# Reordering the preparation ahead of the first attention layer of a two-layer trunk

### Which function is being tuned?

```python
cond = jax.nn.silu(c)
for i in range(DEPTH):                       # DEPTH = 2
    ada = cond @ w_ada[i] + b_ada[i]
    shift, scale, gate = jnp.split(ada[:, None, :], 3, axis=-1)
    h = rms_norm(x, g_pre[i]) * (1.0 + scale) + shift
    u = h @ w_in[i]
    mix_in, z = u[..., :3 * BRANCH_WIDTH], u[..., 3 * BRANCH_WIDTH:]
    if i % N_MIXERS == 0:
        y = stick_breaking_attention(mix_in)
    else:
        j = i // N_MIXERS
        y = diff_attention(mix_in, diff_lambda[j], diff_subln[j], diff_lambda_init(i))
    y = (y * jax.nn.silu(z)) @ w_out[i]
    x = x + gate * rms_norm(y, g_post[i])
# in diff_attention:
lam_full = jnp.exp(jnp.sum(lamf[0] * lamf[1])) - jnp.exp(jnp.sum(lamf[2] * lamf[3])) + lam_init
```

### What does the change do?

Part 2 of the adaLN product also becomes a row on TensorE; the two rows are computed between the transposes (row 0 in two halves around tile 2, row 1 after tile 7), and parts 1 and 3 stay on VectorE. 24 matmuls of a zeroed bf16 tile run on TensorE ahead of the first transpose and 12 behind it. Lambda's products come after the last modulation, its exponent and the sums after it in the second layer. ScalarE squares two tiles ahead of the sigmoid, squares tiles 4 to 7 first and then scales them itself, and loads a table set before phase 1. GpSimd's subtraction for the weights goes in four pieces. q and k of a unit are multiplied in turn in phases 0 and 1 and in the first half of phase 2. The packing on VectorE goes q0, k0, k1, q1, and ScalarE splits the z weights after all six packings.

```diff
...
     LOW = KT // 2
-    LINKS = 3 * 2 + 3
+    LINKS = 3 * 2
     T = ((0, 1), (6, 7), (0, 1), (6, 7), (6, 7), (4, 1), (6, 7), (4, 1))
+    WARM = (24, 12)
     ACC = ((3, 4), (0, 1), (6, 7))
...
+        self.warm = sb("p_warm", [P, self.PIECE], BF16, 204.125)
-        self.lam_sums = sb("p_lam_sums", [P, 4], F32, 127.5)
+        self.lam_sums = m["lam"][:, 4:8]
...
             pool.wait_ge(self.proj.hi_done, done(kind))
-            nc.gpsimd.tensor_tensor(self.w_lo[kind][:, :, :], self.w_raw[kind][:, :, :],
-                                    self.w_hi[kind][:, :, :].bitcast(F32), ALU.subtract).then_inc(self.proj.lo_done, 1)
+            for k in range(0, KT, 2):
+                ins = nc.gpsimd.tensor_tensor(self.w_lo[kind][:, k:k + 2, :], self.w_raw[kind][:, k:k + 2, :],
+                                              self.w_hi[kind][:, k:k + 2, :].bitcast(F32), ALU.subtract)
+            ins.then_inc(self.proj.lo_done, 1)
 
...
         act.preload_act_table_set("sigmoid_and_others")
-        act.wait_ge(self.vec_turned, 1)
-        nc.scalar.activation(self.cond_sig[:, :], self.vec_t[:, 0:KT], ACT.Sigmoid).then_inc(self.cond_sig_done, 1)
-        act.wait_ge(self.lam_sum, 2)
-        nc.scalar.activation(self.lam_sums[:, 2:4], self.lam_sums[:, 0:2], ACT.Exp).then_inc(self.lam_exp, 1)
-
-        def statistics(t):
+
+        def square(t):
             act.wait_ge(self.loaded[t], 16)
+            act.wait_ge(self.squares, t)
             nc.scalar.activation(self.junk[:, :], self.xt[t][:, :], ACT.Square,
                                  accum_out=st[:, 4 * t:4 * t + 1]).then_inc(self.squares, 1)
+
+        def root(t):
             act.wait_ge(self.mean_done, t + 1)
...
                                  ACT.Sqrt).then_inc(self.root_done, 1)
+
+        def scale(t):
+            act.wait_ge(self.rstd_done, t + 1)
+            nc.scalar.activation(self.xt[t][:, :], self.xt[t][:, :], ACT.Copy,
+                                 scale=st[:, 4 * t + 3:4 * t + 4]).then_inc(self.scaled, 1)
 
...
             nc.scalar.activation(m["y"][:, 0:4, t * P:(t + 1) * P], t4, ACT.Copy).then_inc(self.left_kept, 1)
+
+        def keep_row(n):
+            act.wait_ge(self.row_done, n + 1)
+            nc.scalar.activation(self.ada_row[:, :], self.row[0:1, :], ACT.Copy).then_inc(self.row_kept, 1)
 
...
 
-        for t in range(4):
-            statistics(t)
-            if t:
-                keep_left(t - 1)
+        square(0)
+        square(1)
+        act.wait_ge(self.vec_turned, 1)
+        nc.scalar.activation(self.cond_sig[:, :], self.vec_t[:, 0:KT], ACT.Sigmoid).then_inc(self.cond_sig_done, 1)
+        root(0)
+        root(1)
+        for t in range(2, 4):
+            square(t)
+            root(t)
+            keep_left(t - 2)
+        keep_left(2)
         keep_left(3)
-        act.wait_ge(self.row_done, 1)
-        nc.scalar.activation(self.ada_row[:, :], self.row[0:1, :], ACT.Copy).then_inc(self.row_kept, 1)
+        keep_row(0)
         weights_hi(0, self.proj.loaded[0])
...
         for t in range(4, NT):
-            statistics(t)
+            square(t)
+        for t in range(4, NT):
+            root(t)
+            scale(t)
             if t > 4:
                 keep_left(t - 1)
+        act.preload_act_table_set("sigmoid_and_others")
         keep_left(NT - 1)
...
         weights_hi(2, self.v_loaded)
+        keep_row(1)
         act.wait_ge(self.chain, 6)
...
         nc, m, st = self.nc, self.m, self.m["stat"]
-        lam_init = 0.8 - 0.6 * math.exp(-0.3 * 1)
 
...
             nc.vector.reciprocal(st[:, 4 * t + 3:4 * t + 4], st[:, 4 * t + 2:4 * t + 3]).then_inc(self.rstd_done, 1)
+            if t >= 4:
+                return
             dve.wait_ge(self.rstd_done, t + 1)
...
 
-        def accumulate(i):
-            n = i - 1
-            acc, first = self.acc[n % 2], self.OPS * n
-            if n == 2:
-                dve.wait_ge(self.cols_done, 1)
+        def accumulate(n):
+            acc, i, first = self.acc[n], 2 * n + 1, self.OPS * n
             for k in range(KT):
...
             of_scale = slice(KT + batch * self.LOW, KT + (batch + 1) * self.LOW)
-            dve.wait_ge(self.cols_done, 2 * batch + 1)
+            dve.wait_ge(self.cols_done, 2 * batch + 2)
             link(nc.vector.tensor_tensor(m["add_col"][0][:, ks], self.cols[:, ks], m["ada_cols"][:, 0, ks], ALU.add))
...
 
+        nc.vector.memset(self.warm[:, :], 0.0).then_inc(self.warm_set, 1)
         dve.wait_ge(self.cond_sig_done, 1)
...
                                 ).then_inc(self.cond_done, 1)
+        for t in range(2):
+            normalise(t)
         rows = [self.vec_t[:, at:at + n] for at, n in self.ROWS]
...
         nc.vector.tensor_copy(m["lam"][:, 1:2], rows[4])
-        dve.wait_ge(self.lam_loaded, 16)
-        for j in range(2):
-            nc.vector.tensor_tensor_reduce(out=self.lam_prod[:, j, :], in0=self.lam_in[:, 2 * j, :],
-                                           in1=self.lam_in[:, 2 * j + 1, :], scale=1.0, scalar=0.0,
-                                           op0=ALU.mult, op1=ALU.add,
-                                           accum_out=self.lam_sums[:, j:j + 1]).then_inc(self.lam_sum, 1)
-        for t in range(4):
+        for t in range(2, 4):
             normalise(t)
-            if t:
-                keep_right(t - 1)
+            keep_right(t - 2)
+        keep_right(2)
         keep_right(3)
-        accumulate(1)
+        accumulate(0)
         columns(0)
...
         modulate(1)
-        accumulate(2)
-        accumulate(3)
+        accumulate(1)
         columns(1)
         modulate(2)
-        dve.wait_ge(self.lam_exp, 1)
-        link(nc.vector.tensor_tensor(m["lam"][:, 0:1], self.lam_sums[:, 3:4], self.lam_sums[:, 2:3], ALU.subtract))
-        link(nc.vector.tensor_scalar(m["lam"][:, 2:3], m["lam"][:, 0:1], -lam_init, None, ALU.add))
-        link(nc.vector.tensor_scalar(m["lam"][:, 3:4], m["lam"][:, 1:2], 1.0 - lam_init, None, ALU.mult))
+        for r in range(2):
+            nc.vector.memset(m["stick"][r][:, S:S + 1], 1.0).then_inc(self.one_set, 1)
+        dve.wait_ge(self.lam_loaded, 16)
+        for j in range(2):
+            nc.vector.tensor_tensor_reduce(out=self.lam_prod[:, j, :], in0=self.lam_in[:, 2 * j, :],
+                                           in1=self.lam_in[:, 2 * j + 1, :], scale=1.0, scalar=0.0,
+                                           op0=ALU.mult, op1=ALU.add,
+                                           accum_out=self.lam_sums[:, j:j + 1]).then_inc(self.lam_sum, 1)
 
...
 
+        def warm(n):
+            for _ in range(n):
+                nc.tensor.matmul(self.heated[:, :], self.warm[:, 0:P], self.warm[:, :], start=True, stop=True)
+
+        def row(n, h):
+            pe.wait_ge(self.ada_in[2 * n][h], 16)
+            for k in range(h * self.LOW, (h + 1) * self.LOW):
+                mm = nc.tensor.matmul(self.row[0:1, :], m["cond"][:, k:k + 1], self.ada_w[2 * n][:, k, :],
+                                      start=(k == 0), stop=(k == KT - 1))
+            if h:
+                mm.then_inc(self.row_done, 1)
+
         def columns(i):
             at = (0, KT, self.LOW, KT + self.LOW)[i]
-            if i == 0:
-                pe.wait_ge(self.row_kept, 1)
+            if i % 2:
+                pe.wait_ge(self.acc_done, self.OPS * (i // 2 + 1))
             else:
-                pe.wait_ge(self.acc_done, self.OPS * i)
+                pe.wait_ge(self.row_kept, i // 2 + 1)
             for j in range(self.LOW):
                 cols = slice(j * P, (j + 1) * P)
-                if i == 0:
+                if i % 2:
+                    w, one = self.acc[i // 2][0][:, cols], m["ones"][:, 0:1]
+                else:
                     w, one = self.ada_row[0:1, cols], m["ones"][0:1, 0:1]
-                else:
-                    w, one = self.acc[(i - 1) % 2][0][:, cols], m["ones"][:, 0:1]
                 mm = nc.tensor.matmul(self.cols[:, at + j:at + j + 1], w, one, start=True, stop=True)
-            return mm
-
-        def project(kind, phase):
+            mm.then_inc(self.cols_done, 1)
+
+        def project(kinds, phase, picked):
             units, first = self.units(phase)
-            for n, (k, half) in enumerate(units, first):
-                pe.wait_ge(self.hi_done, n + 1)
-                pe.wait_ge(self.lo_done, n + 1)
-                for part in range(MULS):
-                    w = (self.w_hi, self.w_hi, self.w_lo)[part][kind]
-                    h = (m["h_hi"], m["h_lo"], m["h_hi"])[part]
-                    mm = nc.tensor.matmul(m["pm"][self.ACC[kind][half]][:, :], w[:, k, :],
-                                          h[:, k, half * HALF:(half + 1) * HALF],
-                                          start=(k == 0 and part == 0), stop=(k == KT - 1 and part == MULS - 1))
-                if k == KT - 1:
-                    mm.then_inc(self.proj.group_done, 1)
-
+            for n in picked:
```

(99 more changed lines are left out.)

### What did one profiled run look like?

How to read it: one execution, slowest core, us unless ns; L and a number is a source line. 1 busy time by engine, 2 the same in 40 slices (tenths; PEclk the granted TensorE clock), 3 DMA queues, 4 the chain that set the end, 5 groups by cost and what they waited for, 6 DMA issues and landing times. The chain is left out here.

```text
span 1551.0 us, 23600 instructions
## 1 busy us (share of the span) xinstructions
PE 1382.5 (89%) x7154; PEld 1138.9 (73%) x7154; DVE 1057.0 (68%) x1824; ACT 879.3 (57%) x1712; POOL 554.8 (36%) x325
## 2 busy tenths in 40 slices
PE   4688999999999999986997899999999999995898
PEld 2567777777777777775875678887877888784776
DVE  4868888797979797978457656556565656557415
ACT  4346555565656565555445467667676757667322
POOL 1024555555646564636222322121122212122204
PEclk9899999999999999996998899999999999996999
DMA  9012111102021111122034001100100010002014
GB/s 342 28 41 64 46 54 52 56 27 80 28 68 41 54 54 54 54 73 90 1 112 146 28 28 32 37 27 27 41 27 27 27 39 28 27 14 109 0 58 174
DMA packets 112649, 89.82 MB, mean 58 GB/s; under 512 B 2553, under 2 KB 101090, under 8 KB 112610
## 3 DMA queue, kind: packets, MB, share of 16 engines
q1 hardware_dynamic: 112320, 89.15, 18.3%
q10 hardware_dynamic: 290, 0.18, 0.1%
HBM read 80.92 MB, written 8.40 MB: 58 GB/s over the span
## 5 line engine op out<-in xcount | busy, mean ns | idle before, releaser
L674 PE MATMUL bank<-h_hi,w_hi 128*128 128x512 f32 x976 | 396.0, 406 | 9.1 <-POOL h_lo L583 4.5
L674 PE MATMUL bank<-h_lo,w_hi 128*128 128x512 f32 x976 | 393.2, 403 | 0.0
L674 PE MATMUL bank<-h_hi,w_lo 128*128 128x512 f32 x976 | 390.7, 400 | 0.0
L644 POOL TENSOR_TENSOR w_lo<-w_raw,w_hi 128x1024 fp32r<-128x1024 f32 x59 | 159.4, 2701 | 374.6 <-ACT w_hi L638 374.5
L1288 POOL TENSOR_TENSOR a<-a,stick 128x128 f32<-128x128 f32 (+7 forms) x128 | 189.6, 1486 | 251.0 <-DVE stick L1153 251.0
L1153 DVE TENSOR_TENSOR_SCAN stick<-b 128x128 f32<-128x128 f32 (+7 forms) x128 | 204.1, 1594 | 41.4 <-ACT b L1057 41.4
L674 PEld LDWEIGHTS bank<-h_hi,w_hi 128*128 128x128 f32 x976 | 185.9, 190 | 41.6 <-issue 10.0
L674 PEld LDWEIGHTS bank<-h_hi,w_lo 128*128 128x128 f32 x976 | 185.5, 190 | 33.1
L674 PEld LDWEIGHTS bank<-h_lo,w_hi 128*128 128x128 f32 x976 | 185.5, 190 | 30.4
L1056 ACT ACTIVATE a<-bank 128x512 f32<-128x512 f32 (+2 forms) x192 | 94.7, 493 | 90.5 <-PE bank L960 52.6
L1069 ACT ACTIVATE wt_hi<-bank 128x512 fp32r<-128x512 f32 (+2 forms) x192 | 87.8, 494 | 74.8 <-PE bank L976 73.0
(11 more groups left out here) (215 smaller groups left out, 3036.8 us busy)
## 6 DMA issues: line engine op xcount, KB each, us to landing
w_raw<-in_w_in_dram SPq DMA_DIRECT2D x63, 512.0 KB, 4.0
ada_piece<-in_w_ada_dram SPq DMA_DIRECT2D x32, 512.0 KB, 3.8
p_ada<-in_w_ada_dram SPq DMA_DIRECT2D x8, 1024.0 KB, 13.2
wo_raw<-in_w_out_dram SPq DMA_DIRECT2D x8, 1024.0 KB, 9.9
p_x<-in_x_dram SPq DMA_DIRECT2D x8, 512.0 KB, 7.7
o_x<-in_x_dram SPq DMA_DIRECT2D x8, 512.0 KB, 4.1
x_between<-o_res SPq DMA_DIRECT2D x8, 512.0 KB, 2.9
o_x<-x_between SPq DMA_DIRECT2D x8, 512.0 KB, 4.1
```

Of the source, the lines that this page charges most:

```text
L644: self.nc.gpsimd.tensor_tensor(self.m["w_lo"][s][:, :, :], self.m["w_raw"][s][:, :, :], self.m["w_hi"][s][:, :, :].bitcast(F32), ALU.subtr ...
L674: mm = nc.tensor.matmul(self.bank[half][:, :], w[:, k, :], h[:, k, half * HALF:(half + 1) * HALF], start=(i == 0), stop=(i == GROUP - 1))
```

### What were the times without the change?

| what | value |
|---|---|
| time, median of 3 runs | 1553.54 us (1553.09 to 1553.61) |
| the profiled execution, its time / its span | 1552.89 / 1551.0 us |
| busy share of the span: PE, DVE, ACT, POOL | 89%, 68%, 57%, 36% |
| PE busy in 0 to 25 / 25 to 40 / 40 to 55 us | 7.00 / 9.87 / 11.42 us |
| PE busy in 55 to 75 / 75 to 101 / 101 to 115 us | 14.88 / 19.59 / 13.36 us |
| PE busy in 115 to 300 / 300 to 700 us | 170.11 / 368.42 us |
| PE in 84 to 92 us, granted clock 1.00 | 7.51 us busy, 32 matmuls |
| PE in 40 to 44 us, granted clock 0.50 | 3.71 us busy, 9 matmuls |
| PE's waits for VectorE in 0 to 125 us | before L475: 12.4 us; before L502: 12.2 us; before L959: 3.9 us |

### What happened to the run time?

Change in run time: -0.22%.

| | before | changed |
|---|---|---|
| median | 1553.32 us (1552.24 to 1554.47, 14 runs) | 1549.63 us (1548.24 to 1551.52, 14 runs) |
| span of the profiled execution | 1551.0 us | 1547.8 us |

The ratio is 0.9978, with a 95% interval of 0.9971 to 0.9986. The changed kernel is 3.7 us faster, where 8 us were forecast, and the time lies just above the range given (1541.5 to 1549.5).

A forecast was written before the change was run, and what follows sets the result against it. One chain through the first 102 us was taken to set the time, with no engine full. Packing ending near 93 instead of 101.5, less 1 us for the z split and at most 0.8 for lambda: about 8 us, 1545.5 us, range 1541.5 to 1549.5.

The forecast's parts named there:

- The frame: First 102 us: no engine is full, one chain sets the time, and what shortens it reaches the end almost whole.
- the first columns: First adaLN columns on VectorE: near 30.3 instead of 35.59 us, 5.3 us earlier, with the accumulation ending near 29.
- the second columns: Second adaLN columns: become bound by TensorE and come at about 70.5 instead of 75.23 us, 4.7 us earlier in all.
- the last stage: q and k products and packing: packing ends near 93 instead of 101.5 us; the z weights' split may take 1 back.
- The products for q and k in turn: TensorE, before the packing: q and k together fill it while VectorE modulates, so k ends some 7.5 us sooner.
- The give-back: After the six packings: the z weights' split, now behind them all, may take 1 us back.
- the strongest way to miss: Second half's row at low clock, z weights late, first pair waits: about 1 us left, 1552.5 us; within 0.2%: 0.06.
- the late z weights: Start of attention, part of the miss case: z weights come late and the first pair waits for them.
- the row of the second half at the low clock: TensorE before the second columns, part of the miss case leaving only about 1 us: this row runs at low clock.
- The tiles and the row ahead of tiles 2 and 3: Before the first columns: tiles come about 4 us earlier; half goes again because row matmuls (8.18 us) precede tiles 2 and 3.
- the tiles were to be done at 49.5: Tiles 4 to 7, scaled on ScalarE without waiting for VectorE's modulation: their end moves from 55.64 to about 49.5 us.
- Lambda: Second layer: moving its exponent and sums there costs at most 0.8 us.

### Why the direction was right and the size twice too large

**The frame held.** The prediction said that one chain through the first 102 us sets the time and that what shortens it reaches the end. The changed kernel was 4.0 us ahead when the v of the first pair was turned (103.52 instead of 107.49), and 3.7 us faster in the medians (1549.63 instead of 1553.32 us).

**The main cause of the measured 3.7 us.** The change won its time ahead of the second adaLN columns, which come at 71.20 instead of 75.23 us, 4.0 earlier. Of the 4.0, the trace puts 1.0 on the first columns; 2.2 between them and the first product, where GpSimd's subtraction no longer stretches VectorE's first modulation (0.55 us where it took 2.53) and the last column instruction (0.16 where it took 0.87); and 0.8 on the way to the second columns. This division is read from one pair of traces: the subtraction was not put back over the modulation by itself, nor were the earlier squares or the scaling on ScalarE tried alone. Two parts of the change were: without the zero matmuls the kernel took 1550.60 us, 1.0 more, which is not clear of the noise, and with part 2 accumulated on VectorE again it took 1549.76 us, the same. Behind the second columns nothing was won: to the turned v of the first pair 32.32 us pass, where it was 32.26.

**The step of the sum that failed: the last stage.** The prediction had the packing of q and k end 8.5 us earlier (93 instead of 101.5), 3.8 more than the lead it gave the second columns, and 1 us taken back by the later split of the z weights. So this stage was to add 2.8 us. It added nothing:

- The lead at the first logits was 6.5 us, 2.5 more than at the second columns, not 3.8. The products for q and k in turn were to let k end 7.5 us sooner; they ended 5.2 sooner (87.05 instead of 92.28), only 1.2 more than the lead they began with. In the kernel before the 48 products of q and k took 14.7 us; at the measured spacing of 0.227 us they need 10.9, so 3.8 us were all that could be saved. In the changed kernel they took 13.5 us, with a granted clock of 0.50 from 72 to 76 us. The gain at the logits hangs on a cast of VectorE that GpSimd no longer lies over (0.69 us where it took 2.73), and that only because the z weights are split later: with the split put back, and q and k still in turn and the packing still in its new order, the second columns and the first logits were 26.4 us apart, as before the change.
- The give-back was 2.5 us instead of 1. The z weights were ready 1.8 us behind the first logits, and TensorE, idle from 92.5 to 97.45 but for three short matmuls, ran the first z products at a granted clock of 0.50 for about three more matmuls than before (0.7 us). With the z weights split earlier the kernel took 1549.96 us, no less, since GpSimd then stretched the cast to 2.73 us. A subtraction of 2.8 to 3.0 us on GpSimd lies either over the packing or behind it.

Of the two things that were named as the strongest way to miss, the late z weights came true and the row of the second half at the low clock did not: it took 7.03 us, at a granted clock of 1.00.

**The step with the largest error: the first columns.** The prediction had them come 5.3 us earlier, near 30.3; they came 1.0 earlier, at 34.61. Three terms were mis-sized:

- GpSimd's subtraction over VectorE's accumulation, 2.3 us. The accumulation was taken at its old length, although the same change lets ScalarE split the weights, and so GpSimd start, while it runs. Its six steps took 5.92 us instead of 4.06, and the last sum 1.09 instead of 0.69. With the subtraction taken off GpSimd (the low part of the first q and k weights left out) the steps were back at 4.06 us, the first columns came 2.3 us earlier (counted from the first turned tile, as below), and the kernel took 1547.11 us, 2.5 less.
- The tiles and the row ahead of tiles 2 and 3, 1.4 us. The tiles were to come 4 us earlier and to lose half of it behind the row. The first tile was scaled 3.4 us earlier, and nearly all of it went: tile 3 was turned at 23.07 where it was 23.15, and the accumulation began at 24.8, where the forecast end near 29 asks for 23.4. With the tiles turned ahead of the row, tile 3 was turned at 17.32, the first columns came at 28.09, 5.6 us earlier from the first tile, and the kernel took 1546.73 us, 2.9 less. That order removes the overlap of the first point as well, so the two are not added.
- The rest, 0.7 us, lies between the end of the accumulation and the columns. TensorE's last eight column matmuls there took 1.87 us where they took 1.05: after 6.3 us of waiting for the accumulation its granted clock was 0.50.

**The second columns** were forecast at 70.5 and came at 71.20, 4.0 us earlier instead of 4.7. That they were nearly right is luck: they stood 4.3 us late at the first columns, but the way from the first to the second columns took 36.6 us, where the forecast had 40.2 (it was 39.6 before). GpSimd's old overlap at the modulation was not taken out of that stretch, as the new one at the accumulation was not put into the stretch ahead. TensorE was the bound as said (VectorE had finished at 64.9 and waited 6.27 us). But the tiles were to be done at 49.5 and the modulation of the second half started at 52.38, and the row was not what moved these columns: with part 2 on VectorE instead they came only 0.5 us later, counted from the first tile.

**The whole sum.** Of the 4.3 us between the forecast 8.0 and the measured 3.7, 0.7 are missing at the second columns and 2.8 in the last stage; 0.5 is that 8.5 less 1 is 7.5 and not 8; and 0.3 lies between the lead at the turned v and the medians. The error at the first columns has the same size by chance. It is not in this sum, since the stretch behind hid it, but the two kernels in which it was mended were 2.5 and 2.9 us faster in the medians.

**Lambda** in the second layer left no trace in the sum: the lead of 4.0 us at 103 us was still 3.2 to 3.7 us at the end. A cost of up to 0.8 us can't be excluded from that.

The Trainium skill's page "SBUF — State Buffer", in its section on the two separate sides, states that VectorE and GpSimd share one pair of ports by an exclusive lock held for a whole instruction, and that a VectorE instruction with two tensor inputs in SBUF takes part against a GpSimd instruction that reads SBUF. This case's traces agree: a step of two SBUF inputs took 2826 ns beside whole GpSimd instructions of 2781 and 2911 ns, and 743 ns alone.

### What carries over to other kernels?

Before an earlier start is booked as a gain, ask which other engine's work slides along with it and lies over what: here GpSimd's 4.65 us moved from over the modulation to over the accumulation, on the same chain. Ask the same of a gain in the middle of the chain: here 2.5 us at the first logits were gone 8 us later, because what had been moved out of the way was needed next. In a queue that runs in order, work that nobody needs yet (a row, 3.6 us) goes behind what starts the longest chain, even at the price of a short wait. Where two engines lock each other out, cut the one off the chain into pieces; that alone was worth 2.3 us in the medians here.

### What did the runs show of the hardware?

VectorE's one-input instructions were stretched beside GpSimd's subtraction in the kernel before (2.53 us instead of 0.55). In the changed kernel the accumulating steps, with two inputs in SBUF, were stretched as well (a median of 1206 ns instead of 743).

TensorE's granted clock was 0.50 behind waits of a few microseconds (6.3 us ahead of the first columns, 5.0 us with three short matmuls in them ahead of the z products), and so part of a gain was lost again. Two stretches of the changed kernel, from its view by stretches (length, then PE, PEld, DVE, ACT and POOL busy, then granted clock, DMA share and GB/s):

```profile
97.00:101.00 4.00, 3.55 (x8) 2.81 (x9) 0.49 (x1) 1.06 (x1) 2.99 (x3) 0.50 0.26 61
104.00:108.00 4.00, 4.00 (x24) 3.39 (x22) 1.05 (x2) 2.37 (x7) 1.40 (x2) 1.00 0.00 0
```

At 0.50, the lower of the two levels (1.2 GHz), a matmul of 512 columns started every 0.43 us; at 1.00 (2.4 GHz), every 0.23 us. The Trainium skill's page "TensorE: Matmul & The Clock Gate", in the section "Wait — 56ns, not 53.3ns?", gives 426.7 and 215.7 ns for the two levels; the trace agrees with the first and is slightly above the second.

The same row of the second half took 7.03 us in the changed kernel and 9.13 us in the profiled execution with the tiles first, where the granted clock was 0.76 from 48 to 58 us. One trace can therefore hide 2 us of a gain in a stage; that execution took 1548.04 us, the highest of its five. The zero matmuls had a price too: the 24 ahead of the turned vectors took 6.70 to 7.74 us in six profiled executions, and in the two longest cases the vectors were turned 1.0 and 1.1 us later than without them (9.68 and 9.79 instead of 8.67).
